# Requesting and forming the first two modulation pieces of a block kernel's main stage during its K, V and index key projections

## The chip, the cores and the metric

The kernel runs on one core of a Trainium2 chip. The metric is the device time of one execution in microseconds (us), median of several runs.
## The reference

A transformer block in float32 on 256 tokens of width 2048. Six modulation vectors come from one condition vector `c`, and the first part of the block is a mixer:

```python
c_act = silu(c)
mod = c_act @ w_ada + b_ada                      # 6 vectors of 2048
sh1, sc1, g1, sh2, sc2, g2 = split(mod, 6)
h = rmsnorm(x) * (1 + sc1) + sh1
q, k, v, iq, ik, iw, bg, cg, xc, gate_a, gate_b = split(h @ w_in)
y_a = sparse_attention(q, k, v, iq, ik, iw) @ w_a_up   # 64 keys per token, chosen by index scores
y_b = (bg * short_conv(cg * xc)) @ w_b_out
x = x + g1 * ((sigmoid(gate_a) * y_a + sigmoid(gate_b) * y_b) @ w_o)
```

After it come a second norm, routing to 2 of 32 experts, the experts and a last norm. Matrix products of `w_ada` with the one vector `c_act` are where the change lies: `sh1, sc1` are formed at the very start, the other four vectors in pieces of 256 columns spread over later stages.

## The kernel before, in words

The kernel is one program for each engine, tied by semaphores. `PLAN` lists the stages in order (mod, norm1, kv, idx, topk, main, gate, out, norm2, route, fold, expert, last), how many passes each has, and how many events of each slot, bank or semaphore fall into a pass; `before()` and `landed()` turn this into the counts that are waited for. `v` in it is the number of chained VectorE instructions (`link`), each of which waits for the one before.

Weights land in six slots of SBUF, `w0` to `w5`, 2 MB each (in the profile all are `weight_slots`). SP does `claim(slot, stage, pass)`, which waits until the slot is free, and then requests the next load. The order of its requests is written out by hand. Around the change it is: rows of `w_ada` for the first two vectors (L308), K weights in `w4` and V weights in `w5` (L312), index key and index head weights in `w0` (L320), the index query weights in `w1` and `w2`, twice (L326), and then in each of four passes of the main stage: Q in `w3`, CG in `w0`, two `w_ada` pieces in `w4` and `w5` (position 0), XC in `w1`, BG in `w2`, two more `w_ada` pieces in `w4` and `w5` (position 1); L333 are the former, L339 the latter.

A slot is given back by whoever sees its last use: `w4` of the kv stage by VectorE when the K projection is complete (in the loop of L1265), `w5` by ScalarE when the V projection is (L520), `w1` and `w2` of the index stage by ScalarE (L538), `w4` and `w5` in the main stage by the first matmul of `spread_sum` (L911).

TensorE: `project` (L767) multiplies one slot with the transposed activations, 16 matmuls of 128x256 for one 128-column block. The kv stage is the K projection (L767), the V projection (L834), the index key (L841) and the index head weights (L846); the idx stage makes index queries (L767) and scores (L863, L867).

VectorE: a modulation piece is 16 chained instructions on 128x256, `modulation` calling `weigh` (one at L1224, fifteen at L1226), into one of two halves of `acc` (`ada_acc`). TensorE then sums `acc` over partitions in `spread_sum(u)`, u = 0 to 3 (L911 and L913, two matmuls each), and VectorE adds the sum to `modrow` in `mod_row` (L1323). The top-64 selection (L1303 to L1313) is VectorE's alone and lies ahead of the first main pass.

A main pass on VectorE, before the change, is

```python
modulation(4, 0, "main", i, 0)
modulation(5, 1, "main", i, 0)
masked(0)
masked(1)
mod_row(0, "main", i, 0, i * 512)
mod_row(0, "main", i, 1, i * 512 + UNIT)
modulation(4, 0, "main", i, 1)
conv(0)
```

and so on, and on TensorE it is

```python
block_of(0, 1, 0)
staged(1)
logits(0)
logits(1)
spread_sum(0)
block_of(0, 1, 1)
spread_sum(1)
block_of(1, 2, 0)
logits(2)
```

with the rest behind it, `logits` being L877, and `masked` L1335 to L1342. `spread_sum(0)` waits until the first piece is in `acc`, `spread_sum(1)` for the second piece and for `mod_row` of the first, `spread_sum(2)` for the third piece, which uses `w4` again after `spread_sum(0)` has given it back.

Of the kernel before, what the change touches and what calls it, by code (L numbers as in the profile page):

```python
# [21 lines left out]
D = 2048  # L22
S = 256
HALVES = S // P
KC = D // P
N_MOD = 6
HEAD = 64
KV = 4
# [35 lines left out]
UNIT = 256  # L64
# [13 lines left out]
PLAN = [  # L78
    ("mod", 4, dict(w0=1, w1=1, w2=1, w3=1)),
    ("norm1", 1, dict(L0=2, L1=2, T0=2, T1=1, A0=1, A1=1, v=5)),  # L80
    ("kv", 1, dict(w4=1, w5=1, w0=1, A0=3, A1=3, O=1, M=1, v=4)),
    ("idx", 2, dict(w1=1, w2=1, A0=2, A1=2, L0=4, L1=4, qs0=2, qs1=2, rel0=4, rel1=4, v=8)),
    ("topk", 1, dict(v=38)),
    ("main", 4, dict(w3=1, w0=1, w1=1, w2=1, w4=2, w5=2, A0=4, A1=4, L0=2, L1=2, T0=2, T1=2, O=1, M=4,
                     qs0=1, qs1=1, cg0=1, cg1=1, pb0=1, pb1=1, pb2=1, pb3=1, pT0=2, pT1=2, vst=1, acc=4, v=72)),
    ("gate", 8, dict(w0=1, w1=1, w2=1, w3=1, A0=2, A1=2, L0=2, L1=2, M=1, sg0=2, sg1=2, acc=1, v=15)),
    ("spread", 1, dict(L0=3, L1=3, T0=3, T1=3)),
    ("out", 4, dict(w0=1, w1=1, w2=1, w3=1, A0=1, A1=1, T0=1, T1=1, O=2, M=2, acc=2)),
# [31 lines left out]
def block_kernel(nc, x, c, w_ada, b_ada, g_norm_mix, w_in, conv_w, w_a_up, w_b_out, w_o, g_norm_ffn,  # L120
                 w_rg, b_rg, w_re, b_re, w_e_gate, w_e_up, w_e_down, g_norm_final, out):
    ada_v = w_ada[0].rearrange("(p k) n -> p k n", p=P)
# [10 lines left out]
    with ExitStack() as ctx:  # L133
# [8 lines left out]
        W = sb("weight_slots", [P, SLOTS, 4096])  # L142
# [150 lines left out]
        def _(sp):  # L293
            def claim(slot, phase, i=0, pos=0):

                sp.wait_ge(slot_free[slot], before(slot, phase, i, pos) + 1)

            def slot_view(n, k):
                return W[:, n, :].rearrange("p (k n) -> p k n", k=k)
# [14 lines left out]
            for i in range(3):  # L314
# [4 lines left out]
            claim("w0", "kv")  # L319
            sp.dma_start(slot_view(0, KC)[:, :, 0:HEAD + IDX_HEADS], in_v[:, :, COL_IK:COL_BG])\  # L320
                .then_inc(slot_in["w0"], 16)
            with sp.Fori(0, 2) as i:
                for b in range(2):
                    at = sp.snap(i * 512 + COL_IQ + b * UNIT)
                    claim(f"w{1 + b}", "idx", i)
                    sp.dma_start(slot_view(1 + b, KC), in_v[:, :, bass.ds(at, UNIT)])\  # L326
                        .then_inc(slot_in[f"w{1 + b}"], 16)
            with sp.Fori(0, KV) as i:
                for pos, units in enumerate((((3, COL_Q), (0, COL_CG)), ((1, COL_XC), (2, COL_BG)))):
                    for n, col in units:  # L330
                        at = sp.snap(i * UNIT + col)
                        claim(f"w{n}", "main", i)
                        sp.dma_start(slot_view(n, KC), in_v[:, :, bass.ds(at, UNIT)])\  # L333
                            .then_inc(slot_in[f"w{n}"], 16)

                    for b in range(2):
                        at = sp.snap(i * 512 + (2 + pos) * D + b * UNIT)
                        claim(f"w{4 + b}", "main", i, pos)
                        sp.dma_start(slot_view(4 + b, KC), ada_v[:, :, bass.ds(at, UNIT)])\  # L339
                            .then_inc(slot_in[f"w{4 + b}"], 16)  # L340
            with sp.Fori(0, 8) as i:
                def gate_unit(n, col):
                    at = sp.snap(i * UNIT + col)
# [846 lines left out]
        def _(dve):  # L1190
# [3 lines left out]
            def enter(phase, i=0):  # L1194
                place[:] = [before("v", phase, i), 0]

            def leave(phase):
                want = {n: e.get("v", 0) for n, _, e in PLAN}[phase]
                assert place[1] == want, (phase, place[1], want)
# [38 lines left out]
                                st[:, 6 + h:7 + h], None, ALU.mult).then_inc(xn_ready, 1)  # L1238
            leave("norm1")

            enter("kv")
            dve.wait_ge(small_in, 16 * 3)
            for name in ("L0", "L1", "T0", "T1", "A0", "A1"):
# [15 lines left out]
            for b in range(2):  # L1259
# [8 lines left out]
                dve.wait_ge(kd_ready, b + 1)  # L1268
                dve.sem_inc(free[f"A{b}"], 1)

            filled(dve, "A1", "kv", 0, 2)
            dve.sem_inc(slot_free["w0"], 1)
            v.tensor_scalar(iw[:, :, :], bank["A1"][:, 0:32].rearrange("p (h e) -> p h e", h=2),
                            HEAD ** -0.5 * IDX_HEADS ** -0.5, None, ALU.mult).then_inc(iw_ready, 1)
            dve.wait_ge(iw_ready, 1)
            dve.sem_inc(free["A1"], 1)
            leave("kv")

            with dve.Fori(0, 2) as i:
# [33 lines left out]
                link(v.tensor_scalar(amask[r, h, 0:n], work[r, h, 0:n], NEG, None, ALU.mult))  # L1313
            leave("topk")

            def modulation(n, b, phase, i, pos=None):
                dve.wait_ge(slot_in[f"w{n}"], landed(f"w{n}", phase, i, pos))
                weigh(acc[:, b, :], W[:, n, :].rearrange("p (k n) -> p k n", k=KC), range(KC), 0)
# [7 lines left out]
            with dve.Fori(0, KV) as i:  # L1326
                enter("main", i)

                def masked(n):
                    h = n % 2  # L1330
                    filled(dve, f"L{n % 2}", "main", i, n // 2)
                    emptied(dve, f"pb{n}", "main", i)
                    keys = (h + 1) * P
                    p3 = pb[:, n, 0:2 * keys].rearrange("p (a s) -> p a s", a=2)
                    v.scalar_tensor_tensor(out=p3,  # L1335
                                           in0=bank[f"L{n % 2}"][:, 0:2 * keys].rearrange("p (a s) -> p a s", a=2),
                                           scalar=HEAD ** -0.5,
                                           in1=amask[:, h, 0:keys].unsqueeze(1).to_broadcast([P, 2, keys]),
                                           op0=ALU.mult, op1=ALU.add).then_inc(free[f"L{n % 2}"], 1)
                    dve.wait_ge(free[f"L{n % 2}"], before(f"L{n % 2}", "main", i, n // 2) + 2)  # L1340
                    link(v.tensor_reduce(st[:, 24 + 2 * n:26 + 2 * n], p3, AX, ALU.max))
                    v.tensor_scalar(st[:, 8 + 2 * n:10 + 2 * n], st[:, 24 + 2 * n:26 + 2 * n], -1.0, None,  # L1342
                                    ALU.mult).then_inc(lg_ready, 1)

                def normalise(n):
                    dve.wait_ge(exp_ready, i * 8 + 2 * n + 2)
                    link(v.reciprocal(st[:, 24 + 2 * n:26 + 2 * n], st[:, 16 + 2 * n:18 + 2 * n]))
                    for a in range(2):
                        keys = (n % 2 + 1) * P
                        o = pb[:, n, a * keys:(a + 1) * keys]  # L1350
                        last = v.tensor_scalar(o, o, st[:, 24 + 2 * n + a:25 + 2 * n + a], None, ALU.mult)
                    last.then_inc(full[f"pb{n}"], 1)

                def conv(j):

                    filled(dve, f"A{j}", "main", i, 2)
                    if j == 1:
                        dve.sem_inc(slot_free["w1"], 1)
                    filled(dve, f"cg{j}", "main", i)
                    v.tensor_tensor(uT[:, j, 2:], bank[f"A{j}"][:, 0:S], cgT[:, j, :], ALU.mult)\  # L1360
                        .then_inc(free[f"A{j}"], 1)
                    dve.wait_ge(free[f"A{j}"], before(f"A{j}", "main", i, 2) + 2)
                    w = [convc[:, q, bass.ds(i * 2 + j, 1)] for q in range(TAPS)]
                    v.tensor_scalar(yb[:, j, :], uT[:, j, 2:2 + S], w[2], None, ALU.mult)\
                        .then_inc(free[f"cg{j}"], 1)
                    dve.wait_ge(free[f"cg{j}"], before(f"cg{j}", "main", i) + 2)
                    for q in (1, 0):
                        link(v.scalar_tensor_tensor(out=yb[:, j, :], in0=uT[:, j, q:q + S], scalar=w[q],
                                                    in1=yb[:, j, :], op0=ALU.mult, op1=ALU.add))

                modulation(4, 0, "main", i, 0)
                modulation(5, 1, "main", i, 0)
                masked(0)
                masked(1)
                mod_row(0, "main", i, 0, i * 512)
# [3 lines that stand above are left out]
                masked(2)  # L1379
                masked(3)  # L1380
                normalise(0)
                normalise(1)
                mod_row(32, "main", i, 2, i * 512)
                conv(1)
                normalise(2)
                normalise(3)
                modulation(5, 1, "main", i, 1)
                for j in range(2):
                    filled(dve, f"A{j}", "main", i, 3)
                    if j == 1:  # L1390
# [4 lines left out]
                leave("main")  # L1395

            for q in range(4):
                dve.wait_ge(hH_ready, q + 1)
# [306 lines left out]
```

## Time and profile before

| | |
|---|---|
| median of 3 runs (lowest to highest) | 1962.36 us (1960.22 to 1965.06) |
| the profiled execution: time, span | 1960.53 us, 1958.8 us |
| TensorE busy | 1833.9 us, 94% |
| TensorE weight load busy | 1079.3 us, 55% |
| VectorE busy | 679.5 us, 35% |
| ScalarE, GpSimd busy | 415.6 us, 246.9 us |
| read from HBM | 621.80 MB |

The span is the time from the first to the last instruction; what the execution has beyond it is 1.7 us. Shares of busy time are means over stages with different limits, so a stretch of interest is read by itself.

### The profile page before, as it was taken

What the parts mean: (1) busy time and instruction counts of PE and PEld (TensorE: products, weight loads), DVE (VectorE), ACT (ScalarE), POOL (GpSimd) and SP (SyncE); (2) the same over time, 40 slices, a digit from 0 to 9 for tenths busy, and PEclk for the clock granted to TensorE, in tenths of its full rate; (3) what the DMA queues carried; (4) which work ended last, traced back from release to release, by engine and by line L of the source; (5) the groups of instructions that cost most, each with busy time, mean ns of one, the idle gap of its engine ahead of it and who ended that gap; (6) DMA issues with size and microseconds to landing.
All of it is one profiled execution on the core that took longest, in us unless ns stands there. A gap on an engine that the chain in (4) does not pass through costs nothing.

```text
span 1958.8 us, 26483 instructions
## 1 busy us (share of the span) xinstructions
PE 1833.9 (94%) x9923; PEld 1079.3 (55%) x9923; DVE 679.5 (35%) x1341; ACT 415.6 (21%) x598; POOL 246.9 (13%) x125
## 2 busy tenths in 40 slices
PE   4599899998999999997799999999999999999994
PEld 0178788886999998796433333333333333333331
DVE  0022786665353353245442222222222222222223
ACT  1001111112323322433121121121211211212111
POOL 1000000001544553671000000000000000000000
PEclk7899999999999999998799999999999999999998
DMA  9935687976577577795499999999999999999981
GB/s 398 408 117 189 197 284 233 301 232 194 178 245 255 179 237 259 233 292 230 186 386 423 423 418 417 413 421 420 413 416 419 420 417 416 420 412 419 421 366 44
DMA packets 230586, 624.31 MB, mean 319 GB/s; under 512 B 10241, under 2 KB 186393, under 8 KB 187033
## 3 DMA queue, kind: packets, MB, share of 16 engines
q1 hardware_dynamic: 228784, 619.34, 82.9%
q10 hardware_dynamic: 1772, 4.59, 0.6%
q8 instruction: 17, 0.28, 0.1%
q14 instruction: 13, 0.10, 0.0%
HBM read 621.80 MB, written 2.10 MB: 319 GB/s over the span
## 4 chain that ended last, share of the span: by engine, by line
PE 86%; DMA 6%; DVE 5%; issue 1%; ACT 1%; SPq 0%; DVEq 0%; ACTq 0%
PE bank_A L1127 23%; PE bank_T L1113 11%; PE bank_A L767 10%; PE bank_L L1079 6%; PE bank_L L964 6%; DMA weight_slots<-in_w_ada 6%; PE bank_OM L1102 4%; PE bank_A L980 3%; PE bank_A L981 3%; PE bank_A L979 3%; PE bank_T L1102 3%; DVE ada_acc L1226 2%; PE bank_L L1088 2%; PE bank_A L1141 1%; PE bank_A L1033 1%
## 5 line engine op out<-in xcount | busy, mean ns | idle before, releaser
L1127 PE MATMUL bank_A<-weight_slots,region_m 128*64 128x512 f32 x2048 | 452.0, 594 | 1.2 <-ACT region_m L715 1.2
L1127 PEld LDWEIGHTS bank_A<-weight_slots,region_m 128*64 128x64 f32 x2048 | 144.2, 137 | 299.1 <-issue 299.1
L767 PE MATMUL bank_A<-region_a,weight_slots 128*128 128x256 f32 (+1 forms) x1344 | 285.9, 374 | 2.3 <-DVE region_a L1254 2.2
L767 PEld LDWEIGHTS bank_A<-region_a,weight_slots 128*128 128x128 f32 x1344 | 251.0, 193 | 34.3 <-issue 6.4
L1113 PE MATMUL bank_T<-weight_slots,region_m 128*64 128x512 f32 x1024 | 232.3, 595 | 1.4 <-DVE region_m L1656 1.4
L1640 DVE TENSOR_TENSOR x_resid<-x_resid,bank_OM 128x512 f32<-128x512 f32 x130 | 83.5, 683 | 400.3 <-PE bank_OM L1102 400.3
L1226 DVE SCALAR_TENSOR_TENSOR ada_acc<-weight_slots,c_T,ada_acc 128x256 f32<-128x256 f32 x360 | 188.7, 524 | 12.9
L447 POOL TENSOR_TENSOR weights_low<-weight_slots,weights_high 128x1024 fp32r<-128x1024 f32 x64 | 157.7, 2474 | 199.1 <-ACT weights_high L599 197.4
L1660 DVE TENSOR_TENSOR region_m<-bank_T,probs_T 128x1024 f32<-128x1024 f32 x32 | 39.2, 1224 | 333.1 <-PE bank_T L1113 333.1
L979 PE MATMUL bank_A<-h_high,weights_high 128*128 128x256 f32 x512 | 147.9, 289 | 0.0
L981 PE MATMUL bank_A<-h_high,weights_low 128*128 128x256 f32 x512 | 144.9, 283 | 0.0
L980 PE MATMUL bank_A<-h_low,weights_high 128*128 128x256 f32 x512 | 144.9, 283 | 0.0
L1113 PEld LDWEIGHTS bank_T<-weight_slots,region_m 128*64 128x64 f32 x1024 | 70.6, 137 | 134.3 <-issue 132.6
L719 ACT ACTIVATE region_m<-bank_A 128x512 f32<-128x512 f32 x32 | 19.1, 597 | 543.7 <-PE bank_A L1127 543.7
L1079 PE MATMUL bank_L<-region_h,region_m 128*64 128x512 f32 x528 | 122.0, 604 | 1.1 <-DVE region_m L1485 1.1
L964 PE MATMUL bank_L<-region_b,weight_slots 128*128 128x256 f32 x512 | 114.7, 383 | 8.1 <-DMA weight_slots<-in_w_b_out 8.1
L964 PEld LDWEIGHTS bank_L<-region_b,weight_slots 128*128 128x128 f32 x512 | 97.2, 192 | 21.2 <-issue 8.4
L980 PEld LDWEIGHTS bank_A<-h_low,weights_high 128*128 128x128 f32 x512 | 98.2, 192 | 0.4
L979 PEld LDWEIGHTS bank_A<-h_high,weights_high 128*128 128x128 f32 x512 | 98.2, 192 | 0.4
L981 PEld LDWEIGHTS bank_A<-h_high,weights_low 128*128 128x128 f32 x512 | 98.2, 192 | 0.0
L790 PE MATMUL bank_OM<-weight_slots,c_T 128*32 128x512 f32 x256 | 45.2, 846 | 50.8 <-DMA weight_slots<-in_w_ada 38.4
L599 ACT ACTIVATE weights_high<-weight_slots 128x1024 fp32r<-128x1024 f32 x64 | 66.5, 1053 | 119.6 <-PE bank_A L981 87.6
(292 smaller groups left out, 1799.4 us busy)
## 6 DMA issues: line engine op xcount, KB each, us to landing
weight_slots<-in_w_e_gate SPq DMA_DIRECT2D x128, 1024.0 KB, 9.4
weight_slots<-in_w_e_up SPq DMA_DIRECT2D x128, 1024.0 KB, 11.4
weight_slots<-in_w_e_down SPq DMA_DIRECT2D x64, 2048.0 KB, 9.0
weight_slots<-in_w_ada SPq DMA_DIRECT2D x48, 2048.0 KB, 9.8
weight_slots<-in_w_in SPq DMA_DIRECT2D x38, 2048.0 KB, 13.7
weight_slots<-in_w_o SPq DMA_DIRECT2D x8, 2048.0 KB, 11.1
weight_slots<-in_w_a_up SPq DMA_DIRECT2D x16, 512.0 KB, 4.0
weight_slots<-in_w_b_out SPq DMA_DIRECT2D x8, 1024.0 KB, 7.9
```

The lines of the kernel that those rows point to most:

```text
L447: g.tensor_tensor(ringL[:, m % 4], half_block(m), ringH[:, m % 4].bitcast(F32), ALU.subtract)\
L767: last = mm(bank[name][:, t0:S], w[:, k, j * P:(j + 1) * P], hT[:, k, t0:], start=(k == 0), stop=(k == KC - 1))
L964: last = mm(bank[name][:, 0:S], w[:, 8 * half + q, j * P:(j + 1) * P], src[:, q, :], start=(q == 0), stop=(q == 7))
L979: mm(o, wh, hH[:, k, :], start=(k == 0), stop=False)
L980: mm(o, wh, hL[:, k, :], start=False, stop=False)
L981: last = mm(o, wl, hH[:, k, :], start=False, stop=(k == KC - 1))
L1079: last = mm(pairL[g * TILE:(g + 1) * TILE, q * 512:(q + 1) * 512], pg[:, h, :], RH[:, at:at + 512], start=(h == 0), stop=(h == HALVES - 1) ...
L1102: mm(bank[banks[g]], pt[rows, h * P:(h + 1) * P], ysb[rows, q * 512:(q + 1) * 512], start=True, stop=True).then_inc(cmb_done, 1)
L1113: last = mm(pairT[g * TILE:(g + 1) * TILE, q * 512:(q + 1) * 512], actT[:, js, :], w[:, j, g, q * 512:(q + 1) * 512], start=(js == 0), sto ...
L1127: last = mm(A0[g * TILE:(g + 1) * TILE, :], hsel[:, ks % HC, ks // HC, :], w[:, g, k, :], start=(ks == 0), stop=(ks == KC - 1), skip_group ...
L1226: ins = v.scalar_tensor_tensor(out=dst, in0=w[:, k - k0, :], scalar=cs, in1=dst, op0=ALU.mult, op1=ALU.add)
L1640: v.tensor_tensor(o, o, bank[banks[n // 2 % len(banks)][g]], ALU.add).then_inc(add_done, 1)
```

## The change

On SP, the index loads and the first main pass are written out, and the requests are put in another order: after the first two index query loads come the `w_ada` pieces of main pass 0, position 0, into `w4` and `w5`, then Q into `w3`, then the second two index query loads, then CG into `w0`, XC into `w1`, BG into `w2`, and the position 1 pieces. Passes 1 to 3 keep their order in a loop.

On VectorE, `modulation(4, 0, "main", 0, 0)` moves to the kv stage, ahead of the copy of the index head weights, and `modulation(5, 1, "main", 0, 0)` to the end of the kv stage. The first main pass is written out without them, passes 1 to 3 stay a loop with them. `PLAN` counts 34 chained instructions in kv instead of 4, 42 in the first main pass and 72 in each of the others.

```diff
-    ("kv", 1, dict(w4=1, w5=1, w0=1, A0=3, A1=3, O=1, M=1, v=4)),
+    ("kv", 1, dict(w4=1, w5=1, w0=1, A0=3, A1=3, O=1, M=1, v=34)),
...
+            load_idx(0)
+            load_ada(0, 0, 0, 2 * D)
+            load_ada(0, 0, 1, 2 * D + UNIT)
+            load_main(0, 3, COL_Q)
+            load_idx(1)
+            load_main(0, 0, COL_CG)
+            load_main(0, 1, COL_XC)
+            load_main(0, 2, COL_BG)
+            for b in range(2):
+                load_ada(0, 1, b, 3 * D + b * UNIT)
+            with sp.Fori(1, KV) as i:
...
+            modulation(4, 0, "main", 0, 0)
             filled(dve, "A1", "kv", 0, 2)
             dve.sem_inc(slot_free["w0"], 1)
             v.tensor_scalar(iw[:, :, :], bank["A1"][:, 0:32].rearrange("p (h e) -> p h e", h=2),
                             HEAD ** -0.5 * IDX_HEADS ** -0.5, None, ALU.mult).then_inc(iw_ready, 1)
             dve.wait_ge(iw_ready, 1)
             dve.sem_inc(free["A1"], 1)
+            modulation(5, 1, "main", 0, 0)
             leave("kv")
...
-                modulation(4, 0, "main", i, 0)
-                modulation(5, 1, "main", i, 0)
+                if not first:
+                    modulation(4, 0, "main", i, 0)
+                    modulation(5, 1, "main", i, 0)
                 masked(0)
                 masked(1)
...
+            main_run(0, first=True)
+            with dve.Fori(1, KV) as i:
+                main_run(i)
```

## Rows read from the trace of the kernel before

**Rows 1.** Waits of TensorE in 98 to 470 us (total us, times, longest).
```profile
PE bank_OM L911 <- DVE ada_acc L1226: 8.5, 5, 5.0
PE bank_OM L911 <- DVE mod_rows L1323: 1.3, 1, 1.3
```

**Rows 2.** Timeline, first main pass (start, us, engine, line, what, idle before).
```profile
223.03 0.29 DVE L1313 TENSOR_SCALAR attn_mask<-region_h 128x256 f32<-128x256 f32 x1
223.55 0.35 DVE L1224 TENSOR_SCALAR ada_acc<-weight_slots,c_T 128x256 f32<-128x256 f32 x1 [0.22 <-DVE attn_mask L1313]
225.35 1.45 PE L877 MATMUL bank_L<-region_h,q_stage 128*128 x4
231.84 0.79 PE L911 MATMUL bank_OM<-ada_acc,ones 128*128 128x128 f32 x2 [5.04 <-DVE ada_acc L1226]
232.85 8.63 PE L767 MATMUL bank_A<-region_a,weight_slots 128*128 128x256 f32 x32
242.82 0.49 PE L911 MATMUL bank_OM<-ada_acc,ones 128*128 128x128 f32 x2 [1.33 <-DVE mod_rows L1323]
252.29 0.48 PE L911 MATMUL bank_OM<-ada_acc,ones 128*128 128x128 f32 x2 [0.57 <-DVE ada_acc L1226]
```

**Rows 3.** Timeline, end of the first main pass and second pass.
```profile
276.59 0.42 DVE L1323 TENSOR_TENSOR mod_rows<-bank_OM,mod_rows 1x256 f32 x1 [1.53 <-PE bank_OM L913]
277.11 0.35 DVE L1224 TENSOR_SCALAR ada_acc<-weight_slots,c_T 128x256 f32<-128x256 f32 x1
298.20 1.45 PE L877 MATMUL bank_L<-region_h,q_stage 128*128 x4
299.49 0.38 PE L911 MATMUL bank_OM<-ada_acc,ones 128*128 128x128 f32 x2
299.93 7.07 PE L767 MATMUL bank_A<-region_a,weight_slots 128*128 128x256 f32 x32
306.84 0.38 PE L911 MATMUL bank_OM<-ada_acc,ones 128*128 128x128 f32 x2
316.52 0.48 PE L911 MATMUL bank_OM<-ada_acc,ones 128*128 128x128 f32 x2 [0.87 <-DVE ada_acc L1226]
```

**Rows 4.** Windows: length, busy us (instructions) PE, PEld, DVE, ACT, POOL; clock, DMA, GB/s.
```profile
118.00:148.00 30.00, 30.00 (x161) 25.37 (x160) 1.76 (x5) 1.52 (x4) 0.29 (x1) 0.93 0.00 1
148.00:158.00 10.00, 10.00 (x55) 10.00 (x54) 0.00 (x0) 0.33 (x1) 0.00 (x0) 0.87 0.00 0
228.00:234.00 6.00, 2.16 (x7) 1.99 (x8) 5.61 (x13) 0.00 (x0) 0.00 (x0) 0.60 0.00 1
277.00:341.00 64.00, 63.13 (x317) 54.15 (x313) 43.49 (x103) 9.29 (x26) 0.48 (x1) 1.00 0.82 262
```

**Rows 5.** Timeline of the kv stage and the first index scores.
```profile
117.88 0.42 DVE L1265 COPY region_h<-bank_A 64x256 f32<-64x256 f32 x1 [5.23 <-PE bank_A L767]
131.67 0.38 ACT L520 ACTIVATE region_m<-bank_A 128x256 f32<-128x256 f32 x1 [6.62 <-PE bank_A L834]
147.69 0.19 DVE L1273 TENSOR_SCALAR idx_w<-bank_A 128x32 f32<-128x32 f32 x1 [28.08 <-PE bank_A L846]
159.77 0.33 ACT L539 ACTIVATE q_stage<-bank_A 128x192 f32<-128x192 f32 x1 [4.96 <-PE bank_A L767]
160.98 0.35 DVE L1288 SCALAR_TENSOR_TENSOR region_h<-region_h,idx_w 64x128 f32<-64x128 f32 x1 [13.10 <-ACT region_h L545]
```

**Rows 6.** SP's queue: the four requests of the index stage.
```profile
96.75 77.54 SPq L326 DMA_DIRECT2D weight_slots<-in_w_in  x4
```

**Rows 7.** The chain that ended last, second main pass: one transfer into `w4`.
```profile
300.04 8.16 DMA weight_slots<-in_w_ada
```

**Rows 8.** Issues by line, whole span, then 174 to 206 us (count, KB, median us to landing).
```profile
weight_slots<-in_w_ada SPq DMA_DIRECT2D x48, 2048.0 KB, 9.8
...
weight_slots<-in_w_ada SPq DMA_DIRECT2D x2, 2048.0 KB, 17.9
```

**Rows 9.** Page, DMA queues: packets, MB, share of 16 engines.
```profile
q8 instruction: 17, 0.28, 0.1%
```

More of the change, by code:

```diff
@@ L84 @@
     ("main", 4, dict(w3=1, w0=1, w1=1, w2=1, w4=2, w5=2, A0=4, A1=4, L0=2, L1=2, T0=2, T1=2, O=1, M=4,
-                     qs0=1, qs1=1, cg0=1, cg1=1, pb0=1, pb1=1, pb2=1, pb3=1, pT0=2, pT1=2, vst=1, acc=4, v=72)),
+                     qs0=1, qs1=1, cg0=1, cg1=1, pb0=1, pb1=1, pb2=1, pb3=1, pT0=2, pT1=2, vst=1, acc=4)),
+    ("main0", 1, dict(v=42)),
+    ("mainv", 3, dict(v=72)),
     ("gate", 8, dict(w0=1, w1=1, w2=1, w3=1, A0=2, A1=2, L0=2, L1=2, M=1, sg0=2, sg1=2, acc=1, v=15)),
@@ L321, in _, with load_idx, load_main, load_ada @@
                 .then_inc(slot_in["w0"], 16)
-            with sp.Fori(0, 2) as i:
+            def load_idx(i):
                 for b in range(2):
-                    at = sp.snap(i * 512 + COL_IQ + b * UNIT)
+                    at = i * 512 + COL_IQ + b * UNIT
                     claim(f"w{1 + b}", "idx", i)
-                    sp.dma_start(slot_view(1 + b, KC), in_v[:, :, bass.ds(at, UNIT)])\
-                        .then_inc(slot_in[f"w{1 + b}"], 16)
-            with sp.Fori(0, KV) as i:
+                    sp.dma_start(slot_view(1 + b, KC), in_v[:, :, at:at + UNIT]).then_inc(slot_in[f"w{1 + b}"], 16)
+            def load_main(i, n, at):
+                claim(f"w{n}", "main", i)
+                sp.dma_start(slot_view(n, KC), in_v[:, :, bass.ds(at, UNIT)]).then_inc(slot_in[f"w{n}"], 16)
+            def load_ada(i, pos, b, at):
+                claim(f"w{4 + b}", "main", i, pos)
+                sp.dma_start(slot_view(4 + b, KC), ada_v[:, :, bass.ds(at, UNIT)]).then_inc(slot_in[f"w{4 + b}"], 16)
+            load_idx(0)
[9 more added lines that the diff above has]
+            with sp.Fori(1, KV) as i:
                 for pos, units in enumerate((((3, COL_Q), (0, COL_CG)), ((1, COL_XC), (2, COL_BG)))):
                     for n, col in units:
[L331 to L334, printed above, removed]
+                        load_main(i, n, sp.snap(i * UNIT + col))
                     for b in range(2):
[L337 to L340, printed above, removed]
+                        load_ada(i, pos, b, sp.snap(i * 512 + (2 + pos) * D + b * UNIT))
             with sp.Fori(0, 8) as i:
@@ L1239, in _, with modulation @@
             leave("norm1")
+            def modulation(n, b, phase, i, pos=None):
+                dve.wait_ge(slot_in[f"w{n}"], landed(f"w{n}", phase, i, pos))
+                weigh(acc[:, b, :], W[:, n, :].rearrange("p (k n) -> p k n", k=KC), range(KC), 0)
             enter("kv")
@@ L1314, in _ @@
             leave("topk")
-            def modulation(n, b, phase, i, pos=None):
-                dve.wait_ge(slot_in[f"w{n}"], landed(f"w{n}", phase, i, pos))
-                weigh(acc[:, b, :], W[:, n, :].rearrange("p (k n) -> p k n", k=KC), range(KC), 0)
             def mod_row(r, phase, i, pos, at):
@@ L1325, in _, with main_run @@
             dve.wait_ge(modrow_in, 64)
-            with dve.Fori(0, KV) as i:
-                enter("main", i)
+            def main_run(i, first=False):
+                if first:
+                    enter("main0")
+                else:
+                    enter("mainv", i - 1)
                 def masked(n):
@@ L1394, in _ @@
                 mod_row(32, "main", i, 3, i * 512 + UNIT)
-                leave("main")
+                leave("main0" if first else "mainv")
+            main_run(0, first=True)
+            with dve.Fori(1, KV) as i:
+                main_run(i)
             for q in range(4):
```

## The prediction

> **What bounds the kernel now.** I first read the page's busy shares: TensorE is busy for 94% of the span, VectorE for 35%, so VectorE matters only where TensorE waits for it. The view of waits, kept to TensorE and to the kv, idx and main stages, says where that is: the matmuls of `spread_sum` waited five times for a modulation piece, 8.5 us in all with 5.0 the longest, and once 1.3 us for `mod_row` [rows 1]. The reader is to see that one wait of the four passes stands out. The timeline of the first main pass shows its cause: VectorE finishes the top-64 selection at 223.32 and only then begins the first piece (223.55), TensorE has its logits out from 225.35, and stands for 5.04 us until the piece is ready at 231.84 [rows 2]. The same place in the second pass has no wait at `spread_sum(0)`, since VectorE began its pieces at 277.11 while TensorE was still projecting, 21 us ahead of the logits at 298.20 [rows 3]. Third, the windows: in the hollow the granted clock is 0.60 against 1.00 over the whole second pass [rows 4]. 0.60 is most of that stretch at 1.2 GHz, and TensorE had been idle just before; the block of 32 matmuls behind it takes 8.63 us where its twin takes 7.07 [rows 2, 3]. Fourth, the DMA columns of the kv stage: from 118 to 158 us nothing is moved (0.00, 1 GB/s and less) and VectorE has 1.76 us of work in the first 30 of them and none in the next 10 [rows 4]. So there is a hole in both resources that the change wants to use.
>
> **Part 1, the two pieces in the kv stage: cost nothing, with this cover.** A piece is 16 chained instructions; from 223.55 to its sum's use at 231.84 it takes 8.3 us at most [rows 2]. The request for `w4` can go out when VectorE sees the K projection done, at 117.9 [rows 5], since SP is by then waiting at an index slot (its four index requests stretch from 96.75 to 174.3, [rows 6]) and no transfer is under way [rows 4]. A transfer of this shape into an idle memory took 8.16 us [rows 7]: landed at about 126, formed by 134.4. The next thing that VectorE owes is the index head weights at 147.69 [rows 5], 13 us later. What is queued behind the moved piece on VectorE is exactly that copy and the giving back of `w0` and of bank A1, for which TensorE's index projection waits. The `w5` request goes out at 131.7, when ScalarE sees the V projection done [rows 5], and lands at about 140; the second piece starts after the index head weights, at 147.9, ends at about 156.2, and the next VectorE work is the first index score at 160.98 [rows 5], 4.8 us later. If the first cover were gone, each us past 147.5 would be a us of TensorE; if the second were, each past 161.
>
> **Part 2, the SP queue: nothing.** Five requests change places. `w4`, `w5` and then Q's `w3` move ahead of the second index pair. The last of them is asked for right behind `w5` at 131.7; three transfers at 8.2 us each, even one after the other, are over by 157, and the second index pair is not to be had before ScalarE frees `w1`, at 159.8 (ScalarE's copy of the second index block [rows 5]). So the index pair goes out when it did. CG, XC and BG then go out no later than before, as two `w_ada` transfers and Q no longer stand ahead of them. The position 1 pieces stand behind them as before; they wait for `spread_sum`, not for SP. The dynamic requests that become constant ones keep their number and size.
>
> **Part 3, the first main pass: the gain.** With the pieces in `acc` and the masks ready at 223.32, before the logits, pass 0 should run as pass 1 does; the stretch from the first logits to `spread_sum(2)` is the one that differs. Step by step, pass 0 against pass 1 [rows 2, 3]:
> - logits to `spread_sum(0)`: 231.84 - 225.35 = 6.49 against 299.49 - 298.20 = 1.29. Gain 5.20, the wait.
> - `spread_sum(0)` to the end of the block behind it: 241.48 - 231.84 = 9.64 against 307.00 - 299.49 = 7.51. Gain 2.13, the clock.
> - that end to `spread_sum(1)`: 1.34 against -0.16 (the pipelined matmuls overlap). Gain 1.50, the wait for `mod_row`.
> - `spread_sum(1)` to `spread_sum(2)`: 9.47 against 9.68. Loss 0.21.
>
> Sum 8.62 us (26.94 against 18.32). What is late next is already in it: the third piece. Its slot `w4` comes free with `spread_sum(0)`, its transfer takes 8.16 and its forming another 8.3, which is why pass 1 waits 0.87 us at `spread_sum(2)` [rows 3, 7], where pass 0 now waits 0.57 [rows 2]. In pass 0 SP will be standing at that claim, as in pass 1, so I take the same numbers.
>
> The bounds of this sum: below, if the clock part doesn't come, 8.62 - 2.13 = 6.49. Above, if the third piece weren't late at all, 8.62 + 0.87 = 9.49.
>
> The Trainium skill speaks to the clock part (TensorE: Matmul & The Clock Gate, section "What's actually happening"): the low clock is what an idle TensorE falls to, and activity lifts it. By that rule the 2.13 us go with the idle stretch and the sum is 8.62; counting waits alone it would be 6.49. The trace agrees so far as it has 0.60 behind the wait and 1.00 where no wait is.
>
> **Part 4, what is behind.** After `spread_sum(2)` every pass is the same chain of TensorE blocks, 64.23 us from pass 0 to pass 1 (316.52 - 252.29, [rows 2, 3]). Every later request of SP waits for a slot that TensorE's progress frees, so later stages move as a whole and keep the 8.6 us. The clock's low stretches later on may fall a little differently on the shifted work: I allow 2 us either way, the size of the one measured here (2.13).
>
> Written-out code costs VectorE no extra instruction per pass: a body is executed four times either way, and the 32 instructions of two pieces are only moved.
>
> **The sum.** The profiled execution took 1960.53 us, 1.83 under the median of the runs. 1960.53 - 8.62 = 1951.9 for an execution like the profiled one; 1962.36 - 8.62 = 1953.7 as a median. A measurement of this kernel can tell about 0.3%, 5.9 us, from no change.
>
> **Rivals.**
> - *The third piece lands later* (within 0.3%). The stretch to `spread_sum(2)` has no slack: transfer plus forming set it. The 48 `w_ada` transfers have a median of 9.8 us [rows 8]; at 9.8 instead of 8.16 the gain is 7.0 us, at 11.8 it is 5.0 and the median 1957.4. It decides from 10.9 us on. Against it: SP stands at the claim with nothing in flight, as in pass 1.
> - *Given back further on* (within 0.3%). The shift puts a low clock stretch on work that had the high one, by more than the 2 us allowed, or only the wait of 5.20 comes through: 1957.2. Against it: no view shows a resource in the main stage that is fuller in pass 0 than in pass 1.
> - *Instruction supply* (within 0.3%). 17 instruction packets take 0.1% of 16 engines' span [rows 9], about 1.8 us each (0.001 x 1958.8 x 16 / 17). One such wait per loop pass on VectorE's side, three in all, would take 5.5 us back: gain 3.1, median 1959.2. Against it: from the end of pass 0's last `mod_row` (277.01) to pass 1's first instruction (277.11) there is 0.10 us [rows 3]. The Trainium skill (Runtime: NRT & Kernel Launch, section "Instruction fetch mechanics") has straight code fetched ahead and a taken branch to a distant target waiting for its fetch; the 0.10 us show no such wait in the kernel before.
> - *The first piece lands too late* (slower). VectorE then sits at the `w4` landing with bank A1 and the index head weights behind it, and TensorE stops at the index projection. It bites once the transfer takes over 147.5 - 8.3 - 117.9 = 21.3 us, wipes the gain out at 30 us, and is slower by over 0.3% from 36; at 40 us it is 18.7 late against 8.6 gained, a median of 1972.5. The longest comparable landing is 17.9 us, with other transfers ahead of it [rows 8], which would still be hidden; here none is ahead.
>
> **How the numbers follow.** Chances: the forecast, gain 6.5 to 9.5 (with 2 us either way on the later clock), 0.81; third piece late 0.06; given back 0.06; instruction supply 0.03; first piece late 0.04. The forecast's own spread dips under 5.9 us rarely, some 0.01 to 0.02. Faster by over 0.3%: 0.82; within: 0.14; slower: 0.04. The likeliest time is 1953.7. For the range: the forecast's ends are 1962.36 - 9.49 - 2 = 1950.9 and 1962.36 - 6.49 + 1.5 = 1957.4 (not all of the 2 us on top of the lowest gain), which also takes in the first two rivals' values. I take 1950.5 to 1957.5.
>
> **What would show it.** In the changed kernel's profile: L1224 and L1226 at about 126 to 134 and 148 to 156 us; transfers at 118 to 150 where now there are none; the index head weights still at 147.7 and the first score at 161; masks of pass 0 right behind the logits; `spread_sum(0)` without a wait, the granted clock at 1.00 through 228 to 234; `spread_sum(2)` at 243.7 with about 0.9 us of waiting; later stages 8.6 us earlier. The prediction is wrong if logits of pass 0 start later than 225.4, if a new wait shows in idx, or if the 8.6 us at 244 are not still there at the first expert.

## Result: 1950.07 us, and the profile after

| | before | changed |
|---|---|---|
| median (runs) | 1960.81 us (6) | 1950.07 us (6) |
| lowest to highest | 1960.17 to 1965.06 | 1948.31 to 1955.55 |
| ratio, 95% interval | | 0.9945, 0.9934 to 0.9956 |
| profiled execution: time, span | 1960.53, 1958.8 | 1955.55, 1953.6 |
| granted clock over the span | 0.968 | 0.962 |

The change is worth 10.8 us (0.0055 x 1960.81; 8.6 to 12.9 by the interval), where 8.6 was forecast: the forecast gain is the edge of the interval, and 1950.07 lies 0.4 us under the range. The time is 3.6 us under the likeliest one, 1953.7: 2.1 are gain that was not forecast, and 1.55 are the base of the sum, a median of three executions (1962.36) where the six executions have 1960.81. The execution profiled first is the slowest of its six and shows 5.0 us of gain; a second trace of the same kernel (r1 below) is of an execution of 1949.28. I read both.

The two pieces in the kv stage, the counterparts of [rows 5] (timeline: start, us, engine, line, what, idle before):

```profile
118.11 14.34 SPq L336 DMA_DIRECT2D weight_slots<-in_w_ada  x2
127.14 0.35 DVE L1237 TENSOR_SCALAR ada_acc<-weight_slots,c_T 128x256 f32<-128x256 f32 x1 [7.23 <-DMA weight_slots<-in_w_ada]
127.53 7.81 DVE L1239 SCALAR_TENSOR_TENSOR ada_acc<-weight_slots,c_T,ada_acc 128x256 f32<-128x256 f32 x15
148.82 0.19 DVE L1291 TENSOR_SCALAR idx_w<-bank_A 128x32 f32<-128x32 f32 x1 [13.48 <-PE bank_A L859]
149.16 0.35 DVE L1237 TENSOR_SCALAR ada_acc<-weight_slots,c_T 128x256 f32<-128x256 f32 x1
162.93 0.35 DVE L1307 SCALAR_TENSOR_TENSOR region_h<-region_h,idx_w 64x128 f32<-64x128 f32 x1 [5.61 <-ACT region_h L558]
```

The first piece ends at 135.3, and VectorE then still waits 13.48 us for TensorE; the second ends at 157.3, with 5.61 us of idleness ahead of the first index score. Both covers held. The index head weights are 1.1 us later than in [rows 5]: 0.3 us are there ahead of the first piece already (the K projection's copy starts at 118.18 where [rows 5] has 117.88), and the rest goes with a longer low clock stretch in this execution (0.73 in 148 to 158 us below, 0.87 in [rows 4]). The piece ahead of them is not the reason: what VectorE waits for is TensorE.

The first main pass, the counterpart of [rows 2]:

```profile
227.30 1.45 PE L890 MATMUL bank_L<-region_h,q_stage 128*128 x4
228.59 0.38 PE L924 MATMUL bank_OM<-ada_acc,ones 128*128 128x128 f32 x2
229.03 7.07 PE L780 MATMUL bank_A<-region_a,weight_slots 128*128 128x256 f32 x32
235.94 0.39 PE L924 MATMUL bank_OM<-ada_acc,ones 128*128 128x128 f32 x2
245.64 0.48 PE L924 MATMUL bank_OM<-ada_acc,ones 128*128 128x128 f32 x2 [0.89 <-DVE ada_acc L1239]
```

VectorE around the third piece, same trace:

```profile
236.59 0.41 DVE L1338 TENSOR_TENSOR mod_rows<-bank_OM,mod_rows 1x256 f32<-1x256 f32 x1 [5.56 <-PE bank_OM L926]
237.35 0.35 DVE L1237 TENSOR_SCALAR ada_acc<-weight_slots,c_T 128x256 f32<-128x256 f32 x1 [0.35 <-DMA weight_slots<-in_w_ada]
```

From the logits to `spread_sum(2)` it takes 245.64 - 227.30 = 18.34 us, where pass 1 before took 18.32 [rows 3] and pass 0 before 26.94 [rows 2]. The windows around it, to be read against [rows 4] (columns as there):

```profile
148.00:158.00 10.00, 10.00 (x47) 10.00 (x47) 7.82 (x17) 0.33 (x1) 0.00 (x0) 0.73 0.00 0
226.00:245.00 19.00, 18.75 (x87) 15.52 (x85) 10.34 (x23) 2.74 (x10) 0.00 (x0) 1.00 0.74 243
```

TensorE's waits over the whole span (total us, times, longest), to be read against [rows 1]:

```profile
PE bank_OM L1115 <- issue: 8.7, 1, 8.7
...
PE bank_L L977 <- DMA weight_slots<-in_w_b_out: 5.3, 1, 5.3
PE bank_OM L924 <- DVE ada_acc L1239: 3.9, 4, 1.0
```

All four waits of L924 lie in the main stage: 3.9 us against 8.5 before, and the 1.3 us for `mod_row` are gone.

Two of the prediction's signs of being wrong came in this trace: the logits of pass 0 start at 227.30 and not by 225.4, and of the 8.6 us only 5.4 are left at the matmul among the experts that starts at 1300.44 in the kernel before and at 1294.99 here. In r1 neither came: 224.05, and 11.3 us (1289.15).

### The profile page after: what moved, and what is told of

The parts are those of the page before. It is cut to its first block, busy times and chain, and to the rows that moved or that the text cites. A ratio compares the mean times of both kernels' runs of the same rounds, so it can differ in the third digit from the quotient of the medians.

```text
span 1953.6 us, 26348 instructions
## 1 busy us (share of the span) xinstructions
PE 1842.0 (94%) x9923; PEld 1082.1 (55%) x9923; DVE 680.2 (35%) x1341; ACT 416.0 (21%) x598; POOL 246.9 (13%) x125
## 4 chain that ended last, share of the span: by engine, by line
PE 88%; DMA 6%; DVE 3%; ACT 1%; issue 1%; SPq 0%; DVEq 0%; ACTq 0%
PE bank_A L1140 23%; PE bank_A L780 12%; PE bank_T L1126 12%; PE bank_L L1092 6%; DMA weight_slots<-in_w_ada 6%; PE bank_L L977 6%; PE bank_OM L1115 4%; PE bank_A L993 3%; PE bank_A L994 3%; PE bank_A L992 3%; PE bank_T L1115 3%; PE bank_L L1101 2%; DVE ada_acc L1239 2%; PE bank_A L1154 1%; PE bank_A L1046 1%
## 5 line engine op out<-in xcount | busy, mean ns | idle before, releaser
L1239 DVE SCALAR_TENSOR_TENSOR ada_acc<-weight_slots,c_T,ada_acc 128x256 f32<-128x256 f32 x360 | 188.8, 524 | 12.9
L803 PE MATMUL bank_OM<-weight_slots,c_T 128*32 128x512 f32 x256 | 49.4, 915 | 46.8 <-DMA weight_slots<-in_w_ada 34.3
## 6 DMA issues: line engine op xcount, KB each, us to landing
weight_slots<-in_w_e_up SPq DMA_DIRECT2D x128, 1024.0 KB, 11.4
```

Source lines behind the costliest of these rows:

```text
L1239: ins = v.scalar_tensor_tensor(out=dst, in0=w[:, k - k0, :], scalar=cs, in1=dst, op0=ALU.mult, op1=ALU.add)
```

## The experiments

Each ratio is against the kernel before, run on the same chip in the same session (medians there between 1960.57 and 1963.72 us).

| run | median us (runs) | ratio, 95% interval |
|---|---|---|
| r1, changed kernel again | 1950.92 (6) | 0.9952, 0.9935 to 0.9968 |
| r2, written out only | 1962.78 (12) | 1.0002, 0.9992 to 1.0013 |
| r3, requests only | 1962.32 (12) | 1.0001, 0.9990 to 1.0012 |
| r4, one piece | 1950.80 (6) | 0.9948, 0.9932 to 0.9963 |
| r5, gap filled | 1957.97 (12) | 0.9979, 0.9969 to 0.9988 |
| r6, before again | 1961.79 (12) | 0.9998, 0.9989 to 1.0008 |
| r7, early sums | 1947.02 (6) | 0.9924, 0.9907 to 0.9940 |
| r8, both pieces ahead | 1949.92 (6) | 0.9943, 0.9926 to 0.9959 |
| r9, changed, TensorE written out, 20 matmuls | 1959.75 (12) | 0.9987, 0.9977 to 0.9997 |
| r10, changed, TensorE written out | 1947.68 (5) | 0.9923, 0.9908 to 0.9937 |
| r11, before, TensorE written out | 1959.90 (12) | 0.9981, 0.9969 to 0.9993 |
| r12, early sums, TensorE written out | 1944.90 (6) | 0.9910, 0.9895 to 0.9925 |
| r13, as r9 with 5 matmuls | 1954.92 (6) | 0.9965, 0.9952 to 0.9978 |
| r14, with 10 | 1955.43 (8) | 0.9969, 0.9959 to 0.9979 |
| r15, with 15 | 1953.29 (5) | 0.9963, 0.9950 to 0.9975 |
| r16, r10 again | 1946.57 (5) | 0.9928, 0.9915 to 0.9941 |

**Which part of the change gains.** r1 is the kernel unchanged.

> The changed kernel once more, for a second trace. Theory A (the gain is the 8.6 us of the first main pass, and the rest of the measured 10.7 is where the low clock falls): in this trace the logits of pass 0 start at 225.3 to 227.3 us, spread_sum(2) of pass 0 starts 18.3 us behind them, and the time is 1949 to 1955. Theory B (something else is faster too, at the entry of the gate stage, where the first trace had a wait of 5.3 us for w_b_out against 8.1): the wait for w_b_out is again 5 to 6 us here. If A alone holds, that wait is anywhere between 5 and 8 from run to run and in the kernel before as well.

Its logits start at 224.05 and `spread_sum(2)` 18.1 us behind. The wait for `w_b_out` was 6.6 us: neither the 5.3 of the first trace nor the 8.1 of the kernel before.

r2 keeps the places and the order of before and only writes the first pass out (the diff is against the changed kernel, and the counts in `PLAN` follow it):

```diff
             load_idx(0)
-            load_ada(0, 0, 0, 2 * D)
-            load_ada(0, 0, 1, 2 * D + UNIT)
-            load_main(0, 3, COL_Q)
             load_idx(1)
+            load_main(0, 3, COL_Q)
             load_main(0, 0, COL_CG)
+            load_ada(0, 0, 0, 2 * D)
+            load_ada(0, 0, 1, 2 * D + UNIT)
...
-            modulation(4, 0, "main", 0, 0)
             filled(dve, "A1", "kv", 0, 2)
...
-                if not first:
-                    modulation(4, 0, "main", i, 0)
-                    modulation(5, 1, "main", i, 0)
+                modulation(4, 0, "main", i, 0)
+                modulation(5, 1, "main", i, 0)
```

> Only the first main pass and the index loads are written out, on SP and on VectorE; the order of requests and the place of the pieces are those of the kernel before. Theory A: 1.000, within 2 us of the kernel before, 5.0 us of waiting at spread_sum(0). Theory B (constant addresses and counts are themselves worth the missing 2 us): 2 us faster, 0.999, with the shorter wait for w_b_out. Rival of instruction supply: slower by 2 to 6 us.

r3 has the changed order of requests and only the second and third of these hunks.

> The requests of the changed kernel, but both pieces are formed at the head of main pass 0 as before. Theory A: no gain, 1.000, since VectorE and not the transfer was what TensorE waited for; XC and BG land earlier and nobody waits for them. Rival: the order of requests is part of the gain, about 2 us of it, 0.999.

Both measured as no change (within about 2 us either way by their intervals). So neither the writing out nor the requests are worth anything that shows by themselves, and the instruction supply rival, which would have cost 5.5 us in r2, is out; the gain is VectorE's order. r4 moves the first piece alone:

```diff
                 if not first:
                     modulation(4, 0, "main", i, 0)
-                    modulation(5, 1, "main", i, 0)
+                modulation(5, 1, "main", i, 0)
```

> Only the first piece is formed in the kv stage, the second stays at the head of main pass 0 (223.5 to 231.8 us). Theory A: spread_sum(0) has no wait and the clock stays up; spread_sum(1) comes after mod_row of the first piece at about 234.7, under 1 us late; the third piece's transfer sets spread_sum(2) as in the changed kernel. So nearly the whole gain, 7.5 to 8.6 us of the first pass, 0.9955 or so. Rival (each piece brings its half): 4 to 5 us, 0.9975.

It has the whole gain within the intervals, 10.2 us. In its timeline of TensorE the second `spread_sum` comes 0.27 us late and the third when it does in the changed kernel:

```profile
225.33 1.45 PE L890 MATMUL bank_L<-region_h,q_stage 128*128 x4
226.62 0.38 PE L924 MATMUL bank_OM<-ada_acc,ones 128*128 128x128 f32 x2
234.40 0.49 PE L924 MATMUL bank_OM<-ada_acc,ones 128*128 128x128 f32 x2 [0.27 <-DVE mod_rows L1337]
...
243.77 0.48 PE L924 MATMUL bank_OM<-ada_acc,ones 128*128 128x128 f32 x2 [0.46 <-DVE ada_acc L1239]
```

The second piece fits beside the block behind `spread_sum(0)`; moving it brought nothing that could be measured. r8 forms both pieces ahead of the index head weights.

> The changed kernel with both pieces formed ahead of the index head weights. w5 lands at about 140.5 us, the second piece ends at 148.7 where the copy is due at 147.7 to 148.8: a loss of 0 to 1 us against the changed kernel, since ScalarE's and TensorE's work on bank A0 covers some of it. Rival: the copy gives back A1 and w0 late and the index stage stands for more, 3 us or more.

No loss could be measured. Its second piece was formed from 139.58 to 147.75, and the copy came at 147.77: just in time.

**What sets `spread_sum(2)` now.** r7, on top of the changed kernel, sums earlier in all four passes:

```diff
                 staged(0)
+                spread_sum(0)
                 block_of(0, 1, 0)
                 staged(1)
+                spread_sum(1)
                 logits(0)
                 logits(1)
-                spread_sum(0)
                 block_of(0, 1, 1)
-                spread_sum(1)
...
+                mod_row(0, "main", i, 0, i * 512)
                 masked(0)
                 masked(1)
-                mod_row(0, "main", i, 0, i * 512)
                 mod_row(0, "main", i, 1, i * 512 + UNIT)
```

> The changed kernel with spread_sum(0) behind the second Q block, spread_sum(1) ahead of the logits and the first mod_row ahead of the masks, in all four passes: w4 is given back 7 us earlier, so the third piece is formed when spread_sum(2) wants it. If the transfer of the third piece is what sets spread_sum(2), as the prediction has it, the wait of 0.9 to 1.2 us goes in each pass: 3.6 us faster than the changed kernel, 0.9930 against the kernel before if that has 0.9948. Rival (VectorE's own order sets it): nothing gained.

It came out 3.7 us faster by the ratios than r8, the variant of the changed kernel in the same session (0.9924 against 0.9943, 2.9 us by the medians); the intervals overlap. The waits of L924 are gone from the main stage, and pass 0 has the third piece formed from 229.70 to 237.84, where TensorE asks for it at 242.61. That fits the path through the transfer of the third piece, but r7 doesn't single it out: it moves `spread_sum(1)` and `mod_row` too, and in the changed kernel the second `mod_row` ends at 237.00, only 0.35 us before the third piece's weights have landed (the two VectorE rows above). The transfer is the last of the two, by that little.

**Is the clock part a part of its own?** r5 is the kernel before with work for TensorE in its idle stretch (diff against the kernel before):

```diff
-            with pe.Fori(0, KV) as i:
+            def main_pass(i):
...
                 logits(1)
+                if isinstance(i, int):
+                    emptied(pe, "O", "main", 0)
+                    for q in range(20):
+                        mm(bank["O"][:, 0:S], unit(0)[:, q % KC, P:2 * P], hT[:, q % KC, :],
+                           start=True, stop=True, skip_group_check=True)
                 spread_sum(0)
...
+            main_pass(0)
+            with pe.Fori(1, KV) as i:
+                main_pass(i)
```

> The kernel before, with 20 matmuls of 128x256 more on TensorE between the logits and spread_sum(0) of pass 0 (into a bank that is overwritten later), 4.3 us of work in the idle stretch of 5.0 us. The wait for VectorE stays, only TensorE's idleness goes. Theory A1 (the clock part of the gain is 2.1 us, as in the first trace): 0.9989, 2.1 us faster. Theory A2 (that trace showed a mild case; averaged over runs the low clock costs more there, which is the missing part of the gain): 4 us faster, 0.998, with a first block of 7.1 us in every trace. If the low clock has nothing to do with it: 1.000.

I had mis-sized the filler: one float32 matmul shows as two records that start 0.216 us apart, and the 20 took 8.6 us. `spread_sum(0)` was therefore 3.2 us late, but the low clock stretch was gone, the block behind took 7.07 us (timeline of r5):

```profile
226.43 8.80 PE L936 MATMUL bank_OM<-region_a,weight_slots 128*128 128x256 f32 x40
235.06 0.38 PE L911 MATMUL bank_OM<-ada_acc,ones 128*128 128x128 f32 x2
235.51 7.07 PE L767 MATMUL bank_A<-region_a,weight_slots 128*128 128x256 f32 x32
...
243.94 0.35 DVE L1232 TENSOR_SCALAR ada_acc<-weight_slots,c_T 128x256 f32<-128x256 f32 x1
252.16 0.49 PE L911 MATMUL bank_OM<-ada_acc,ones 128*128 128x128 f32 x2 [0.56 <-DVE ada_acc L1234]
```

And `spread_sum(2)` starts at 252.16, 0.1 us from where it did [rows 2]. It is luck that the late `spread_sum(0)` cost nothing: the block behind it ended at 242.58, just when VectorE had `mod_row` done (242.57). What carries the reading is VectorE's chain in the kernel before, which has no idle time between the start of the first piece at 223.55 and the end of this `mod_row`:

```profile
242.35 0.41 DVE L1323 TENSOR_TENSOR mod_rows<-bank_OM,mod_rows 1x256 f32 x1
...
244.02 0.33 DVE L1224 TENSOR_SCALAR ada_acc<-weight_slots,c_T 128x256 f32<-128x256 f32 x1
```

`mod_row` ends at 242.76 and lets `spread_sum(1)` go at 242.82; the slow block was over at 241.48 [rows 2]. The third piece starts at 244.02, behind the second `mod_row`. In r5 the first `mod_row` starts at 242.16. VectorE set `spread_sum(2)` in the kernel before, whatever TensorE's clock. Most of the 4.1 us that r5 gained, 3.3, are elsewhere, in one wait near the end. TensorE's waits in r11, the kernel before with its first pass written out and no filler (total us, times, longest):

```profile
PE bank_L L967 <- DMA weight_slots<-in_w_b_out: 6.9, 1, 6.9
PE bank_OM L1105 <- issue: 5.5, 1, 5.5
```

The latter, ahead of the last combination of expert results, is 5.5 us in every kernel with that pass written out (r5, r9 to r16) and 8.5 to 8.9 in all others; in the timeline of the kernel before it is

```profile
1938.49 2.08 PE L1102 MATMUL bank_OM<-region_m,region_a 64*128 64x512 f32 x4 [8.85 <-issue]
```

The wait stands behind TensorE's loop over seven overflow tiles, whose body, the code of a whole tile, is skipped each time. The DMA view shows what moves meanwhile (packets, MB, share): in the kernel before, from 1929.6 to 1938.5 us,

```profile
q8 instruction: 2, 0.03, 1.8%
```

and in r11, whose wait of 5.54 us ends at 1935.79, from 1930.3 to 1935.8 us,

```profile
q8 instruction: 1, 0.02, 1.1%
```

> The kernel before with TensorE's first main pass written out, nothing else: 0.9983, 3.3 us faster, by the shorter wait at L1102 near the end. Against r10 it gives the change once more in another layout: 8.6 us if the prediction's sum is the whole of it, 10 to 11 if the extra belongs to the change. Against the gap filled kernel (0.9979) it gives what the low clock stretch of pass 0 costs: 0 to 1 us if VectorE sets spread_sum(2) whatever TensorE's clock is, 2.1 us if the clock part counts.

r11 agrees with the 3.3 us (3.7 by its ratio, 1.4 to 6.1 by the interval). Filling the idle stretch on top of that (r5 against r11) is worth 0.9 us by the means, 1958.0 and 1958.9, and 0.4 by the ratios, which is within their scatter.

**Where the missing 2 us are.** r6 is the kernel before, for a second trace.

> The kernel before once more, for its trace. Theory A: 5.0 us of waiting at spread_sum(0), wait for w_b_out between 5.3 and 8.1, 26.9 us from the logits to spread_sum(2). Theory A2: that stretch is longer than 26.9 us here. Theory B: the wait for w_b_out is again near 8 us.

To find where the kernels part I took the start of the same matmul in each trace. Up to `spread_sum(2)` of pass 0 the changed kernels (first trace, r1, r4, r8, r10) gain 8.5 to 8.8 us on the kernel before, counted from their own logits; up to the end of the main stage 0.3 us change. From there to the experts (the matmul that starts at 1300.44 in the kernel before) five of them change by -1.1, +1.4, +1.1, +1.8 and +0.5 us, and the unchanged ones other than the reference trace (r6, r2, r3, r11) by -4.6, -2.6, -2.5 and 0.0. Mean +0.7 against -1.9 with the reference's zero: 2.6 us, about as much as is missing. They lie at three places: the entry of the gate stage, where the wait for `w_b_out` is 8.1, 7.9, 6.4, 5.8 and 6.9 us in the unchanged and 5.3, 6.6, 6.6, 6.3 and 6.6 in the changed kernels; and two stretches near 785 and 965 us, where some traces have a low clock for longer. The windows 770 to 800 and 940 to 980 us of the kernel before, first trace (columns as in [rows 4]):

```profile
770.00:800.00 30.00, 25.47 (x163) 17.98 (x163) 10.04 (x12) 16.31 (x24) 10.59 (x4) 1.00 0.84 278
940.00:980.00 40.00, 28.75 (x127) 12.58 (x127) 20.71 (x74) 5.62 (x7) 1.95 (x4) 0.80 0.34 137
```

and the same windows of its second trace, r6:

```profile
770.00:800.00 30.00, 25.46 (x149) 16.86 (x149) 11.62 (x15) 15.54 (x23) 10.57 (x4) 0.94 0.82 274
940.00:980.00 40.00, 28.73 (x120) 14.51 (x121) 19.62 (x72) 3.74 (x5) 1.95 (x4) 0.72 0.29 114
```

1.00 against 0.94 and 0.80 against 0.72 cost 1.7 and 1.6 us, and they came together in every trace that had them: r6, r2, r3, of the changed ones the first, and r7, r12 and r13. The kernel before has them in one of its two traces, and so has the changed kernel: that is scatter of single executions, or how often they come depends on where the work stands. r9 and r10 ask: the changed kernel with TensorE's first pass written out (the diff of r5), with and without the 20 matmuls, which put `spread_sum(2)` back to 252.

> The changed kernel with TensorE's first main pass written out too and the same 20 matmuls (40 passes of the array, 8.6 us as the trace of the gap filled kernel shows) between logits and spread_sum(0) of pass 0. spread_sum(2) of pass 0 should then start at about 252.0, where it does in the gap filled kernel before. Theory C1 (the change is worth only what spread_sum(2) moves by, and all else is where the low clock and the instruction fetches fall): same time as the gap filled kernel, 0.9979 of the kernel before, within 1.5 us. Theory C2 (the changed order or layout of SP and VectorE is worth 2 us more by itself, at the entry of the gate stage): 2 us under it, 0.9969.

> The changed kernel with TensorE's first main pass written out, nothing else. If the 3.3 us that the gap filled kernel won at L1102 near the end are the layout of TensorE's code, they are here too: 3.3 us under the changed kernel, 0.9933 or so, and the wait there is 5.5 us instead of 8.8. Against r9: the pure worth of 8.3 us at spread_sum(2) of pass 0; additive 8.3 us, more (10 to 11) if the later low clock stretches depend on where the work stands.

r9 came out with r11, not under it (C2 asked for 0.9969, outside r9's interval), so theory C2 is out: the new order and layout have no gain of their own behind pass 0. But between r9 and r10 `spread_sum(2)` moves by 8.5 us and the time by 12.1 (medians; 12.6 by the ratios). And r11 against r10 gives the whole change as 0.0058, 11.4 us, once more. r13 to r16 fill in between:

```diff
-                    for q in range(20):
+                    for q in range(5):
```

> r10 (changed kernel, TensorE's first pass written out, 1947.4 us mean) with 5 matmuls, 2.2 us of TensorE work, between logits and spread_sum(0) of pass 0. Additive theory (each us of delay costs one us): 1949.6, 0.9934. Position theory (where the later stretches stand decides on 2 to 3 us more): somewhere along the way from 0 to 20 matmuls the cost runs ahead of the delay; here anything from 1949.6 to 1952.5.

> The same with 10 matmuls, 4.3 us. Additive theory: 1951.7, 0.9945. Position theory: 1951.7 to 1954.7.

> The same with 15 matmuls, 6.5 us. Additive theory: 1953.9, 0.9956. Position theory: 1953.9 to 1957.5.

> r10 once more, as the zero of this row. Same as r10 within 1 us, 1947.4, 0.9923. If it comes out at 1949 to 1950, part of the 12.7 us between r9 and r10 was the five runs that r10 had, and the additive theory stands.

| matmuls | late at spread_sum(2), from the traces | cost against r10 and r16, from the ratios | this trace's span over r16's: ahead of the logits, from them to spread_sum(2), behind it |
|---|---|---|---|
| 0 (r10) | 0.0 us | | 2.0, 0.0, 1.4 us |
| 5 | 1.9 us | 7.7 us | 1.6, 1.9, 4.9 us |
| 10 | 4.2 us | 8.5 us | 3.5, 4.2, -0.1 us |
| 15 | 6.4 us | 7.4 us | 1.2, 6.4, 0.5 us |
| 20 | 8.5 us | 12.1 us | 1.5, 8.5, 1.9 us |

(The cost is the ratio less 0.99255, the mean of r10 and r16, times 1962; each carries about 2.5 us of uncertainty.) The zero repeats within 0.0005. A delay of 1.9 us costs 7.7, and three times that delay costs no more. In the medians the additive theory doesn't hold: on top of itself a delay costs between 1 and 6 us, and with that uncertainty the four extras (3.7 us on average) are hardly told apart.

The traces, one execution each, do not place this extra behind the delay. Each has its own delay at its full size. Of the rest, r14 has all of its 3.4 us and r15 1.2 of its 1.6 us ahead of the logits, in work that the delay comes after, and r10 differs from r16, the same kernel, by 3.3 us. Only r13 has a large part behind, 4.9 us, 3.1 of them in the two low clock stretches near 785 and 965 us. So that the position of the work decides the extra is a reading of the medians, not shown; another one is untested: the matmuls also lengthen TensorE's program, which in r11 was enough to move a wait by 3.3 us (that one wait is 5.5 us in r9 to r16).

**The best version.** r12 is r7 with TensorE's first pass written out.

> The early sums kernel with TensorE's first main pass written out: both gains together, 3.3 us under the early sums kernel (0.9924), so 0.9907.

0.9910, 17.7 us faster than the kernel before and the fastest of this study, though its interval overlaps that of r10.

## Why the prediction was wrong

- *The step that failed*: part 4, "later stages move as a whole and keep the 8.6 us", with 2 us either way; and with it the base of the sum. The gain of the first pass came as forecast, and the measured whole is 10.8 us at first, 9.4 in r1, 10.2 in r4, 11.2 in r8 and 11.4 between r11 and r10. Each interval reaches 8.6 or its edge, but all five lie above it: about 2 us more come from outside the stretch that was summed. The base was the median of three executions, 1962.36, where six have 1960.81; from 1960.81 the same range would be 1949.0 to 1955.9 and hold the 1950.07. So the miss by 0.4 us takes both. Behind the first pass single executions scatter by more than the 2 us that I allowed, sized by one low clock stretch: from the logits on, the two traces of the kernel before are 5.5 us apart, the two of the changed kernel 3.1. What the extra gain belongs to stays open. The medians of r9 and r13 to r15 suggest that it depends on how far the work moved and not on what moved it; their traces put part of the extra ahead of the logits, in work that a delay behind them can't reach. How much each of the three places has is read from ten traces and not settled by an experiment.
- *What bounds pass 0*: right. VectorE's late pieces were the wait; with them gone the first pass runs as the second (18.34 us against the 18.32 forecast), and both cuts of the change that leave VectorE's order (r2, r3) gain nothing.
- *Part 1, covers*: right to 1.3 us, with starts at 127.14 and 149.16. r4 adds that the first piece alone brings the gain, which the prediction didn't see.
- *Part 2, SP's queue*: right; r3 is 1.0001, and the second index pair went out with its slot.
- *Part 3, the sum of 8.62*: right in size, 8.5 to 8.8 us in five traces. Its split was not. The 2.13 us for the clock were named as a bound of their own (6.49 without them), and r5 has that clock back with `spread_sum(2)` where it was. In the kernel before, TensorE's low clock was covered by VectorE's chain, so the clock line and the waits around it were one wait for VectorE, counted in several pieces; the total is right because it is the plain difference to pass 1. The 0.57 us at pass 0's `spread_sum(2)` were VectorE's chain too, and not the transfer: the slot was free from 231.84 on, 8.16 us of transfer are over at about 240 to 241, and the piece starts at 244.02. The Trainium skill (TensorE: Matmul & The Clock Gate, section "What's actually happening") has an idle TensorE at the low clock and activity lifting it. The traces agree, as the low clock went with the idle stretch (0.60 in [rows 4], 1.00 in the windows above); it had no price in that place.
- *The rivals*: none came. The third piece landed in 8.32 us, the first far inside its cover, no instruction wait showed on VectorE. The price of that rival was taken from the 17 packets of queue 8, which are TensorE's. A wait with instruction packets in it does exist there, near the end, and the change doesn't touch it.

## What to carry to other kernels

Where a loop's first pass has a wait that its second has not, the second pass prices the fix: here the twin stretch gave 18.32 us and the chip 18.34. Don't split such a difference into "wait" and "clock" before looking which engine's chain ends last without the low clock. Take the base of the sum from more than three executions where their scatter (4.8 us here) is nearly half of the gain. And give everything behind the change an uncertainty of several us of its own, measured if possible by delaying the fast kernel in two or three steps, with more than one trace of each; here that term is a fifth of the result.

## What the hardware showed that I had not expected

- The medians of shifted kernels were not additive: 5, 10, 15 and 20 matmuls in pass 0 cost 7.7, 8.5, 7.4 and 12.1 us, where TensorE was late by 1.9, 4.2, 6.4 and 8.5.
- Writing out one TensorE loop pass in the main stage shortened a wait 1700 us later, behind skipped loop bodies, from 8.5 to 8.9 us down to 5.5 us, and the instruction packets in it from two to one. The Trainium skill (Runtime: NRT & Kernel Launch, section "Instruction fetch mechanics") has a taken branch wait for the fetch of a target that is not at hand; the packets inside the wait agree with that. Why the one layout needs a packet less is not shown.
- TensorE can be at the low clock while it is fully busy: 10.00 us busy of 10.00 at 0.73 behind the 64 matmuls of 128x16 in the kv stage.
- One float32 matmul of 128x256 is two records that start 0.216 us apart (each reads 0.379 us), 20 of them 8.6 us.
